# Trunk kernel: write-backs of the bfloat16 weights in other tiles, another load order at the start, and other sums of squares in some norms

**Profile.** One profiled execution on the slowest core, in us unless ns is written; L12 is line 12 of the kernel. 1 busy time (PEld: TensorE's weight loads), 2 busy tenths in 40 slices (PEclk: granted clock), 3 DMA queues, 4 the chain that ended last, 5 costly groups with the idle time before them and its releaser, 6 DMA issues.

```text
span 3201.4 us, 49846 instructions; the slowest of 8 cores (3181.9 to 3201.4 us)
## 1 busy us (share of the span) xinstructions
PE 3060.9 (96%) x15861; PEld 1404.8 (44%) x15861; DVE 1648.9 (52%) x2559; ACT 1329.6 (42%) x1944; POOL 327.6 (10%) x575
## 2 busy tenths in 40 slices
PE   7898997999999999999999999999999999999998
PEld 3343443444444444444444444453444544445343
DVE  4662652636446463645454554646646456463543
ACT  4551542525345352524333444435434344443531
POOL 1011000010001001001111011110111101111000
PEclk9899998999999999999999999999999999999999
DMA  9799667687867778677566384662756638456234
GB/s 184 208 208 204 230 139 232 165 219 209 195 213 184 241 177 236 188 196 234 185 214 206 113 269 136 200 211 83 237 184 204 220 117 259 147 180 218 78 112 158
DMA packets 170201, 607.84 MB, mean 190 GB/s; under 512 B 22832, under 2 KB 23088, under 8 KB 169136
## 3 DMA queue, kind: packets, MB, share of 16 engines
q1 hardware_dynamic: 124416, 437.62, 42.6%
q0 software_dynamic: 45536, 167.02, 22.5%
HBM read 590.66 MB, written 88.34 MB: 212 GB/s over the span
## 4 chain that ended last, share of the span: by engine, by line
PE 67%; DVE 10%; DMA 9%; issue 7%; ACT 6%; DVEq 1%; POOL 0%; SPq 0%; ACTq 0%; POOLq 0%
PE ps L937 67%; DVE sb_arena L1528 4%; DMA wffnb<-sb_wF 3%; ACT sb_arena L1296 2%; ACT L1296 2%; DMA sb_wF<-wffn 1%; DVE sb_ssum L1528 1%; DMA sb_wM<-wmix 1%; DMA sb_xr<-x 1%; ACT sb_sq L1296 1%; DVE sb_hTF L1536 1%; DMA sb_wM<-wmixb 1%; DMA sb_xr<-mid 1%; DVE sb_xr L1528 1%; DVE sb_arena L1536 1%
## 5 line engine op out<-in xcount | busy, mean ns | idle before, releaser
L937 PE MATMUL ps<-sb_hTF,sb_wF 128*128 128x512 bf16 x5632 | 1245.0, 379 | 24.1 <-ACT sb_gb L1296 9.8
L937 PEld LDWEIGHTS ps<-sb_hTF,sb_wF 128*128 128x128 bf16 x5632 | 542.1, 98 | 684.0 <-issue 50.4
L937 PE MATMUL ps<-sb_act,sb_wF 128*128 128x512 bf16 x2816 | 636.3, 380 | 20.6 <-DMA sb_wF<-wffn 10.0
L1528 DVE TENSOR_TENSOR sb_act<-sb_gb,ps 128x512 bf16<-128x512 bf16 x352 | 241.0, 686 | 575.9 <-PE ps L937 384.7
L1296 ACT ACTIVATE sb_arena<-ps 128x512 bf16<-128x512 f32 (+4 forms) x584 | 389.3, 707 | 351.0 <-PE ps L937 326.0
L937 PE MATMUL ps<-sb_hTm,sb_wM 128*128 128x512 bf16 x1840 | 417.7, 385 | 17.2 <-ACT sb_arena L1296 6.1
L1528 DVE TENSOR_TENSOR sb_arena<-sb_arena 128x512 f32<-128x512 f32 (+12 forms) x430 | 359.2, 852 | 133.0 <-ACT sb_arena L1296 102.5
L937 PEld LDWEIGHTS ps<-sb_act,sb_wF 128*128 128x128 bf16 x2816 | 265.6, 98 | 352.3 <-issue 50.6
L1296 ACT ACTIVATE sb_gb<-ps 128x512 bf16<-128x512 f32 x352 | 206.7, 595 | 468.4 <-PE ps L937 461.0
L1296 ACT ACT_TABLE_LOAD x164 | 210.4, 1283 | 421.0 <-PE ps L937 408.6
L1528 DVE TENSOR_TENSOR sb_xr<-ps,sb_xr 128x512 f32<-128x512 f32 x240 | 163.3, 688 | 362.8 <-PE ps L937 343.5
(11 more groups left out here) (101 smaller groups left out, 1775.1 us busy)
## 6 DMA issues: line engine op xcount, KB each, us to landing
sb_wF<-wffnb SPq DMA_DIRECT2D x446, 512.0 KB, 4.4
sb_wM<-wmixb SPq DMA_DIRECT2D x275, 512.0 KB, 5.8
sb_wF<-wffnb SPq DMA_DIRECT2D x58, 384.0 KB, 3.5
sb_xn<-mid POOLq DMA_DIRECT2D x36, 512.0 KB, 15.3
sb_wF<-wffn POOLq DMA_DIRECT2D x34, 512.0 KB, 11.8
sb_xr<-x POOLq DMA_DIRECT2D x32, 512.0 KB, 11.5
mid<-sb_xr POOLq DMA_DIRECT2D x32, 512.0 KB, 5.5
wffnb<-sb_wF SPq DMA_DIRECT2D x30, 512.0 KB, 10.5
```

The costliest lines, as they stand in the source:

```text
L937: return pe.matmul(out, lhsT=lhsT, rhs=rhs, start=st, stop=sp, skip_group_check=True)
L1528: return dve.tensor_tensor(out=out, in0=in0, in1=in1, op=op)
```

**Timings so far.**

| what | value |
|---|---|
| median of 3 runs | 3259.76 us (3202.65 to 3542.67) |
| the profiled execution | 3202.96 us, its span 3201.4 us |
| spans of the 8 cores | 3181.9 to 3201.4 us |
| granted TensorE clock, by core | 0.989 to 0.991 |
| busy: TensorE matmul | 3060.9 us (96%) |
| busy: VectorE, ScalarE, GpSimd | 1648.9, 1329.6, 327.6 us |
| HBM read, written | 590.66 MB, 88.34 MB |
| queue of SyncE, of GpSimd | 437.62 MB, 167.02 MB |

**Task.**

```python
def rmsnorm(x, w):
    xf = x.astype(F32)
    y = xf * lax.rsqrt(jnp.mean(xf * xf, axis=-1, keepdims=True) + EPS)
    return (y * w.astype(F32)).astype(x.dtype)

def swiglu(h, w_gate, w_up, w_down):
    return (jax.nn.silu(h @ w_gate) * (h @ w_up)) @ w_down

def reference(x, ...):
    ...
    for layer in range(2):
        h = rmsnorm(x, mix_norm[layer])
        if layer == 0:                   # p = h @ w_in_even, split in q, f, i, g, u, v
            x = x + concat([hgrn2(...), spatial_gating(...)]) @ w_out_even
        else:                            # p = h @ w_in_odd
            x = x + concat([conformer_conv(...), mla(...)]) @ w_out_odd
        h = rmsnorm(x, ffn_norm[layer])
        x = x + swiglu(h, ffn_gate[layer], ffn_up[layer], ffn_down[layer])   # d_ff = 2816
    return rmsnorm(x, final_norm)
```

**Modification.**

- Write-backs: of layer 0's feed-forward blocks, 18 are now written back in tile 1 (14 of gate and up, from block 4 on, and the even ones 22 to 28 of down) and 16 in tile 0. Before it was 6 (the odd ones of down) and 28. A block that is written back in tile 1 is loaded as float32 in tiles 0 and 1.
- The casts of layer 1's weights begin in tile 2, not late in tile 1.
- Load order: six mixer blocks go out first, then tile 1's input, then the constants; the scan mask is made by memsets, and the gating bias waits for the twelfth mixer block.
- The first two norms are added by VectorE like the others and take two bfloat16 matmuls each.
- The feed-forward norms of layer 1 and the very last norm take VectorE's float32 sum in one float32 matmul, without the split.
- In slots 0 and 1 the order of some steps moves; TensorE takes the second half of projection Pg of tile 1 later.

```diff
         add("Pf", 0, 1, 2, 3)
         add("Pi", 0, 1, 2, 3)
         add("Pq", 0, 1, 2, 3)
-        add("Pg", 0, 1)
-        nm("sq", 0, 1)
-        add("Pg", 2, 3)
+        add("Pg", 0, 1, 2, 3)
         add("kt", 0, 1)
         add("sp", 0)
-        add("sv", 0)
-        nm("sq", 2, 3)
         add("Pv", 0)
         add("sp", 1)
         add("Pv", 1)
-        nm("sq", 4)
         add("sp", 2)
         add("Pv", 2)
-        nm("sq", 5)
         add("sp", 3)
         add("Pv", 3)
-        nm("sq", 6)
-        add("Pu", 0, 1)
-        nm("sq", 7)
-        add("Pu", 2, 3)
+        nm("ns")
+        add("Pu", 0, 1, 2, 3)
         add("po", 0, 1, 2, 3)
         add("pn", 0, 1, 2, 3)
+        add("sw", 0)
         return out
     add("Pf", 0, 1, 2, 3)
     add("su", 0)
...
     add("Sc", 0)
     add("Ed", 0)
     add("Eb", 0)
+    nm("sq", 0, 1)
     add("Pq", 0, 1, 2, 3)
     add("kp", 0)
     add("sv", 0)
-    nm("sq", 0, 1)
+    for c in range(1, NC):
+        nm("sa", c)
+        if c < 7:
+            nm("sq", c + 1)
+    nm("nd")
     add("Pg", 0, 1, 2, 3)
-    nm("sq", 2, 3)
     add("kt", 0, 1)
     add("sp", 0)
     add("Pv", 0)
-    nm("sq", 4)
     add("sp", 1)
     add("Pv", 1)
-    nm("sq", 5)
     add("sp", 2)
     add("Pv", 2)
-    nm("sq", 6)
     add("sp", 3)
     add("Pv", 3)
-    nm("sq", 7)
-    nm("nd")
     add("pr", 0, 1, 2, 3)
+    nm("ns")
     add("Pu", 0, 1, 2, 3)
     add("vs", 0)
+    nm("nh", *range(NC))
     add("po", 0, 1, 2, 3)
-    nm("ns")
-    nm("nh", *range(NC))
     add("vn", 0)
+    add("sw", 0)
     add("gn", 0)
     add("z", 0, 1, 2, 3)
     return out
...
         add("Pg", 2, 3)
         nF("nh", *range(NC))
         add("Pq", 0, 1)
-        F(1)
+        F(1 if s > 1 else 0)
         add("Pq", 2, 3)
-        F(1)
+        F(1 if s > 1 else 2)
         add("kp", 0)
         F(2)
         add("kt", 0, 1)
...
     return out
 
 
-def by_tensor(kind, s):
-    return kind == "m" and s <= 1
+def whole_sum(kind, s):
+    return kind == "F" and s >= NT or kind == "fin" and s == NST - 1
 
 
 def psum_uses(step):
 
     what, s = step[0], step[1]
-    if what == "sv":
+    if what == "sw":
         return [((-1, "w"), None)]
     if what == "F":
         ch = step[2]
...
 
 
 def kept_tile(b):
-    return 1 if b >= NCH and b % 2 else 0
+    return 1 if b in (22, 24, 26, 28) or 4 <= b < NCH and b % 4 != 3 else 0
 
 
 def ffn_unit(i):
...
         late = [("Pf", 1, k) for k in range(4)] + [("Pi", 1, 0), ("Pi", 1, 1)]
         late += [("z", 0, k) for k in range(4)] + [("Pi", 1, 2), ("Pi", 1, 3)]
         second = lead + len(first_slot())
-        tensor_steps = steps[:lead] + first_slot(tensor=True) + late + [st for st in steps[second:] if st not in late]
+        later = [("Pg", 1, k) for k in (2, 3)] + [("ns", "F", 0)]
+        tensor_steps = steps[:lead] + first_slot(tensor=True) + late
+        for st in steps[second:]:
+            if st == later[-1]:
+                tensor_steps += later
+            elif st not in late and st not in later:
+                tensor_steps.append(st)
 
         ps = es.enter_context(nc.psum_tensor("ps", [128, 8, 512], F32))
         bank_full = [semaphore("bank%d_full" % i) for i in range(8)]
...
                 n = norm_no[kind, s]
                 u = U[s, "n" + kind]
                 free(u)
+                if whole_sum(kind, s):
+                    pe.wait_ge(*summed.at(n, 6))
+                    mm(u.ps, onesf, ssum[:], True, True).then_inc(u.fsem, 1)
+                    return
                 for w in range(2):
-                    pe.wait_ge(*halved.at(n - 2, w))
+                    pe.wait_ge(*halved.at(split_no[n], w))
                     i = mm(u.ps, onesb[:], split[:, w, :], w == 0, w == 1)
                 i.then_inc(u.fsem, 1)
-
-            def add_squares(s, c):
-                n = norm_no["m", s]
-                u = U[s, "nm"]
-                if c == 0:
-                    free(u)
-                pe.wait_ge(*squared.at(n, c))
-                i = mm(u.ps, onesf, sq[c % 2][:], c == 0, c == NC - 1)
-                if c == NC - 1:
-                    i.then_inc(u.fsem, 1)
-                elif c:
-                    i.then_inc(first_summed.sem, 1)
 
             def gate_up(p, ch):
                 for k, nm in enumerate(("g", "u")):
...
 
             def square_sum(kind, s, c):
                 n = norm_no[kind, s]
-                if c and not by_tensor(kind, s):
+                if c:
                     dve.wait_ge(*squared.at(n, c))
                     if c > 1:
-                        dve.wait_ge(*squares_added(n, c - 2))
+                        dve.wait_ge(*summed.at(n, c - 2))
                     tt(ssum[:], sq[0][:] if c == 1 else ssum[:], sq[c % 2][:], ALU.add).then_inc(summed.sem, 1)
 
             def split_sum(kind, s):
-                if by_tensor(kind, s):
+                if whole_sum(kind, s):
                     return
                 n = norm_no[kind, s]
-                dve.wait_ge(*squares_added(n, 6))
+                dve.wait_ge(*summed.at(n, 6))
                 dve.tensor_copy(out=split[:, 0, :], in_=ssum[:]).then_inc(halved.sem, 1)
-                dve.wait_ge(*halved.at(n - 2, 0))
+                dve.wait_ge(*halved.at(split_no[n], 0))
                 tt(split[:, 1, :], ssum[:], split[:, 0, :], ALU.subtract).then_inc(halved.sem, 1)
 
             def scale(kind, s, c):
...
                 dve.wait_ge(*u.empty)
 
             dve.memset(onesf, 1.0)
+            i = step(dve.memset(scanm, 1.0))
+            dve.wait_ge(dve_step, i)
+            dve.memset(scanm.rearrange("p (c t) -> p c t", t=64)[:, :, 0], 0.0)
             dve.memset(onesb[:], 1.0).then_inc(setup_dve, 1)
             dve.wait_ge(const_cols, 16)
             for st in steps:
...
                                      in_=cvz[32 * f:32 * f + 32, a::4, :]).then_inc(conv_out, 16)
 
             def cast_next(p, ch):
-                if to_cast and (1 < p < NT - 1 or p == 1 and ch > 16) and ch % 2:
+                if to_cast and 1 < p < NT - 1 and (ch % 2 or ch == 10):
                     ring, dst, src, n = to_cast.pop()
                     pool.wait_ge(*U[p, "u", ch].full)
                     pool.dma_start(out=dst[:, 0:n], in_=src[:, 0:n]).then_inc(w1_cast[ring], 16)
 
             for q in range(4):
                 load_residual(0, q)
-            for i in range(3):
+            for i in range(6):
                 load(pool, "M", i)
+            for q in range(4):
+                load_norm(1, q)
             pool.dma_start(out=consts[:], in_=consts_d).then_inc(const_pool, 16)
             pool.dma_start(out=sguw, in_=sguw_d).then_inc(const_pool, 16)
-            load(pool, "M", 3)
-            for q in range(4):
-                load_norm(1, q)
-            for i in range(4, HOMES):
+            for i in range(6, HOMES):
                 load(pool, "M", i)
             for st in steps[4:]:
                 what = st[0]
...
                 else:
                     tile, b = mblocks[i]
                     n, src, dst, kept = mixer_blocks(tile)[b][0], mw(tile, b), wmixb_d[0][b], wM_kept[home_of(i)]
-                    if i == 0:
-                        sp.wait_ge(wM_cast[KEEP_AFTER], 16)
                 sp.wait_ge(*src[1])
                 sp.dma_start(out=dst[:, 0:n], in_=src[0][:, 0:n]).then_inc(kept, 16)
...
                 sp.dma_start(out=Mq.bitcast(I32), in_=pos_d[seq:seq + 1, j * T:(j + 1) * T].partition_broadcast(128)).then_inc(pos_in, 16)
 
             sp.dma_start(out=cols[:], in_=cols_d).then_inc(const_cols, 16)
-            sp.wait_ge(xr_in[3], 16)
+            sp.wait_ge(wM_cast[KEEP_AFTER], 16)
             sp.dma_start(out=sgubias, in_=sgubias_d.partition_broadcast(128)).then_inc(const_sp, 16)
-            sp.dma_start(out=scanm, in_=scanm_d.partition_broadcast(128)).then_inc(const_sp, 16)
             for st in steps:
                 what = st[0]
                 begun, ended = block_steps(st)
```

More of the change, by code:

```diff
@@ L507, in psum_uses @@
         return [((s, "d", q, c), c if NT <= s + 1 < NST else 2 * (q % 2) + c)] if kg == 0 else []
-    if what == "sq":
-        return [((step[2], "nm"), 7)] if by_tensor(*step[1:3]) and step[3] == 0 else []
     if what == "ns":
-        return [] if by_tensor(*step[1:3]) else [((step[2], "n" + step[1]), None)]
+        return [((step[2], "n" + step[1]), None)]
     if what == "y":
@@ L634, in build_program @@
     sguw_d = din("sgu_wT", [128, 4, 128])
-    scanm_d = din("scan_mask", [1, T])
     wmix_d = [din("wmix%d" % l, [NBM[l], 128, WBLK]) for l in range(2)]
@@ L684, in build_program @@
                     if bank is None:
-                        bank = ring % (7 if at < second else 8) if at < first else 4 + ring % 4
+                        bank = ring % 8 if at < first else 4 + ring % 4
                         ring += 1
@@ L706, in build_program @@
         onesb = sb("onesb", [128, 128], BF16)
+        onesf_t = sb("onesf", [128, 128], F32)
+        onesf = onesf_t[:]
```

(26 more changed lines are left out.)

**Estimate beforehand.** TensorE, busy 96% of the span, was the bound: only its waits and own work could shrink. Terms 10 + 10 - 4 - 1 + 5 + 5 = 25 us off 3203 gave 3178 us, range 3150 to 3212.

**Effect.** Run time went down by 1.2%.

The changed kernel takes 0.9875 of the time before (95% interval 0.9854 to 0.9897), so it is 1.25% faster: some 40 us off 3203 us, where 25 us were forecast. Its profiled execution took 3164.86 us, 38.1 us less than that of the kernel before and inside the range. The medians of all executions, 3170.43 us after and 3232.4 us before, hold disturbed ones; the ratio does not.

A forecast was written before the change was run, and what follows sets the result against it.

The forecast's parts named there:

- Tile 0: Tile 0's feed-forward part: taking 12 write-backs out returns 10 of the 14.5 us TensorE waits for float32-cast blocks.
- Tile 1: Tile 1's down part and output projection: 10 of 23.4 us waited come back, less 4 us of new small stops.
- the start: First norms of tiles 0 and 1, without sixteen float32 matmuls: 1 us lost in tile 0, 5 us gained in tile 1.
- Layer 1's norms: Nine later norms with one float32 matmul: 1 us of chain each, TensorE sees half, some 5 us gained.
- The first norm: Tile 0's norm at the chain's head: VectorE's adds and the split replace float32 matmuls of some 0.94 us; 1 us lost.
- Tile 1's norm: Tile 1's eight float32 matmuls cost 7.5 us in a stretch with other waits too; 5 us gained by dropping them.
- The way to the other side: Tile 1: float32 loads behind SyncE's in-order write-backs come late, eighteen blocks at 1.5 us, nothing gained in tile 0; about 3230 us.

**Why the forecast was right, and where it missed.**

**The main cause.** The change moved write traffic out of the two places where DMA held TensorE up. Before, 28 of the 34 feed-forward blocks were written back in tile 0, beside their own float32 loads, with the DMA engines busy for 0.98 of 160 us; then six blocks of tile 1's down part were written back with three casts of layer 1's weights just ahead. With the old choice of blocks put back alone, the kernel took 0.9935 of the time before instead of 0.9875: 0.0060, or 19 of the 40 us. With the old start of the casts put back alone it took 0.9898, some 7 us more, though the intervals overlap (0.9874 to 0.9921, and 0.9854 to 0.9897). The two together, put into the kernel before, gave 0.9937, half of the result. The other half came with the rest: 10.1 us up to tile 0's output projection, where new sums of squares, a new order of steps and the scan mask by memsets were not taken apart, and 7.0 us from tile 8's output projection on, by layer 1's norms.

**Direction: right. Size: low.** The forecast was 25 us, to 3178 us, inside a range of 3150 to 3212 us; the measured ratio makes it 40 us. In the stretches between output projections (medians of the eight cores) the terms were: tile 0, 10 us forecast and 9.3 measured; tile 1, 6 and 16.9; the start, 4 and 10.1; layer 1's norms, 5 and 7.0; and 5.3 us lost in tiles 3 to 7, for which there was no term. So the terms were 18 us too low together, and the loss that was not foreseen hid 5 of them.

**Tile 0: right.** Ten of the 14.5 us that TensorE waited for float32 blocks were to come back; the time from tile 0's output projection to tile 1's went from 198.6 to 189.3 us, and back to 199.3 with the old choice of blocks. Why it did was tested: twelve writes of 512 KB from another source, which no buffer waited for, brought it to 201.9 us. The median float32 load took 11.7 us to land before, 8.1 changed and 11.8 with those writes. The real write-backs landed late too (GpSimd waited 73.5 us for them instead of 13.3), so slow loads and buffers that come free late are not told apart. The Trainium skill's page "DMA: Bandwidth & Descriptors", section "Issuing engines are not separate DMA queues", says that DMAs started by different engines run on the same 16 DMA engines and interleave; this trace agrees, as SyncE's writes slowed GpSimd's loads by 3.7 us each.

**Tile 1: mis-sized.** The forecast gave back 10 of the 23.4 us that TensorE waited there and took off 4 for the new float32 loads, 6 us net. Measured were 16.9 us: 6.2 from tile 1's output projection to tile 2's and 10.7 from there to tile 3's. Two things were sized too low. First, the stop of 12.1 us at tile 2's output projection came from a queue that had fallen behind: SyncE issues in order and waited 54.9 us for six write-backs to land, each of the last five was issued within 1 us of the landing before it, and the last, which took 13.6 us to land among GpSimd's loads of x, stood ahead of the output weights. The stop vanished (at most 1.0 us on any core), and came back whole (11.86 us) with the old choice of blocks. With four late blocks, the last of them the last of the part, 5 us were lost in that stretch and nothing that the total shows, and the stop came back on one core of eight. The sum of the waits is not what makes the stop: with the old start of the casts SyncE waited 45.9 us in all, and TensorE stopped for 0.6 us at most. Second, the three casts of layer 1 ahead of the down part were given no price of their own; put back, they cost 14.3 us between the output projections of tiles 1 and 2. The 4 us for the new loads was about right: the new choice makes that stretch 3.3 us longer when the casts start late, and 8.1 us when they start early.

**The first norm: wrong sign.** VectorE's adds and the split were to cost 1 us more than TensorE's float32 sums. Instead the first projection's first matmul started at 18.99 us and not at 21.86 on the profiled cores, and at 20.1 and not at 22.4 in the median of the eight. The step that failed was the price of a float32 matmul: 0.94 us was taken from a row with four instructions, but one float32 matmul of 128x512 is two instructions (32 records before for 16 squares), so it cost twice that at the start, 1.7 to 1.9 us. ScalarE had to wait for TensorE before it could reuse the two square buffers; VectorE's add takes 0.69 us and keeps up. The Trainium skill's page "FP8 and Floating Point Precision", section "TensorE Precision Notes", counts four passes through the array for a true float32 matmul; the rows don't show passes. The two records of one such matmul took 1.10 us together where they were shortest in the norms of layer 1, 2.9 times the 0.379 us of one in bfloat16.

**Tile 1's norm: mis-sized.** Its eight matmuls were counted as 7.5 us, of which 5 would be gained. They are sixteen instructions and took 9.5 us, and the whole stretch up to the first output projection came 10.1 us earlier, not 4. With the old order of the first loads put back it stayed at 108.3 us, so the load order is not the reason; how much of the 10.1 us is due to the sums, and how much to the order of steps, no run shows.

**Layer 1's norms: right in total, by luck in part.** Nine norms with one float32 matmul were to bring 5 us, from 1 us of chain each of which TensorE would see half; the last half became 7.0 us shorter, and with the split put back it was 1552.6 us again, exactly as before. Two steps missed and made up for each other: from the end of VectorE's last add to the end of the matmul it took 1.85 us before and 1.24 after, so 0.61 us less and not 1, since the float32 matmul was priced too low here too; and TensorE saw all of it, not half. Eight such norms make 4.9 us; where the other 2 us come from stays open. The last norm of all gained 0.8 us on some cores and nothing on others. On the profiled core, from the end of VectorE's last add to ScalarE's next step, it took 2.15 us before and 2.26 after: the float32 matmul took 2.01 us for both instructions, at a granted clock of 0.51, the 1.2 GHz level, after TensorE had stood still for 2.59 us. On the core where that clock was 1.00, after the same 2.59 us, the two instructions took 1.10 us and the step came after 1.34.

**Not foreseen: tiles 3 to 7.** Their stretch became 5.3 us longer (933.6 to 938.9), with 16.1 us of TensorE's waits for DMA between 560 and 1640 us on the profiled core, where there had been 0.3. That core is no measure of the others: its stretch took 949.1 us, those of the other seven 932.4 to 939.4. The casts of layer 1 now come twelve to a tile instead of eleven and three before. The two kernels with the old casts took 933.6 and 934.9 us there, the seven with the new ones 936.3 to 940.3. That points to the casts, but these differences are hardly more than the scatter of 2 or 3 us, so it is not shown.

**The way to the other side** was 18 late blocks at 1.5 us each, for 3230 us. They cost 3 to 8 us in tile 1, not 27. In the kernel before, that tile's gate and up part had room in its DMA engines (a share of 0.46 from 400 to 450 us), which fits this but was not tested.

**What to carry to other kernels.**

When the same bytes must be written at some time, look at the DMA share stretch by stretch: moving 12 write-backs of 512 KB out of a stretch with a share of 0.98 gave 9 us, though 6 MB more were read in all. A queue that issues in order and waits for its own write-backs hands its delay to whatever stands behind them, so a long stop for one tensor can come from another tensor's landing; read that queue's waits and not only the stopped engine's, in order of time and not only their sum. For small sums over partitions, compare the whole chain: one float32 matmul in place of a split and two in bfloat16 made it 0.61 us shorter, while eight in a row took 9.5 us of TensorE. And count instructions and operations apart before a price is read from a row.

**What was not expected of the hardware.**

- A 128x512 float32 matmul shows as two instructions of 592 ns at least, 862 ns in the median in the first 20 us of the kernel before. At the very end of the changed kernel both took 2.01 us on the core where the granted clock was 0.51, and 1.10 us on the one where it was 1.00, though TensorE had stood still for 2.59 us on both. One in bfloat16 shows as one of 379 ns.
- Twelve writes of 512 KB on SyncE's queue raised the median landing time of GpSimd's float32 loads from 8.1 to 11.8 us, and GpSimd's waits for write-backs from 13.3 us in 3 to 73.5 us in 8.
- One 384 KB write-back took 16.1 us to land when it was issued among loads of x on the other queue, and 7.9 us when it was issued just before them.
